# Quarter-weight sums on GpSimd, weight loads one pass ahead, norm squares added on VectorE, one list for the tail of the first feed-forward block

### What does this kernel compute?

```python
def ffn_sublayer(x, g_pre, g_post, shift, scale, gate, w_in, w_out):
    h = modulate(rmsnorm(x, g_pre), shift, scale)
    a, b = jnp.split(h @ w_in, 2, axis=-1)          # 1024 -> 2 x 2816
    y = (jax.nn.silu(a) * b) @ w_out                # 2816 -> 1024
    return x + MACARON_WEIGHT * gate[:, None, :] * rmsnorm(y, g_post)
# in the layer:
h_lat = ffn_sublayer(h_lat, ...); h_ctx = ffn_sublayer(h_ctx, ...)
a_lat = modulate(rmsnorm(h_lat, norm_pre[l, 1]), m_lat[3], m_lat[4])
a_ctx = modulate(rmsnorm(h_ctx, norm_pre[l, 1]), m_ctx[3], m_ctx[4])
... h @ p["w_in"] ...                               # projections of the token mixing
```

### Which lines change?

Four parts. (1) The loads of the two weight tiles are asked for one pass earlier, and some low parts and units of VectorE's list change places. (2) The four weight sums of a pass go from VectorE to GpSimd. (3) In the first four of the six norms VectorE adds the eight squared blocks into one, and TensorE makes one product with the ones instead of eight. (4) The projections at the tail (`kv`, `side`) are cut into single blocks `kq`, and one list spreads them between norm steps and the `own` columns; two of the buffers of the `own` weights move so that the fourth can be loaded earlier. In the prologue one norm root of ScalarE comes later, and the first product of the second matrix waits for its banks one by one.

```diff
 # (1) loads and order
         def first_sync(sp):
+            w1_load(sp, 2)
             ada_load(sp, 0)
...
                 unit_load(1)
-                if n + 1 < H:
-                    w1_load(sp, n + 1)
+                if n + 2 < H:
+                    w1_load(sp, n + 2)
 # VectorE, pass n
-                unit(0)
                 if n > 1:
                     s_low(dve, n, 3)
                     s_low(dve, n, 4)
+                unit(0)
...
                 c11(n)
+                if n > 1:
+                    s_low(dve, n, 5)
+                    s_low(dve, n, 6)
                 unit(1)
-                for e in (5, 6, 7):
-                    s_low(dve, n, e)
+                if n > 1:
+                    s_low(dve, n, 7)
                 if not value:
                     u_low(dve, n, 0)
                 if n + 1 < H:
-                    for i in range(4):
-                        s_sum(dve, n + 1, i)
+                    s_low(dve, n + 1, 0)
                 unit(2)
-                if n + 1 < H:
-                    s_low(dve, n + 1, 0)
...
-                unit(3)
                 u3(n)
                 c22(n)
+                unit(3)
...
+                else:
+                    for s in range(2):
+                        y_low(dve, s)
 # (2) sums on GpSimd
-        def s_sum(dve, n, i):
+        def s_sum(pool, n, i):
...
-            dve.tensor_tensor(comb[:, i], a, b, op).then_inc(s_comb, 1)
+            pool.tensor_tensor(comb[:, i], a, b, op).then_inc(s_comb, 1)
...
+        def first_pool(pool):
+            for n in range(1, H):
+                for i in range(4):
+                    s_sum(pool, n, i)
 # (3) squares
+        SUMMED = 4
...
+        def norm_accumulate(dve, q, n, k):
+            w = CHUNKS[q.steps[n][1]][1]
+            dve.wait_ge(q.squared, n * DK + k + 1)
+            if k >= 2:
+                dve.wait_ge(q.summed, n * (DK - 1) + k - 1)
+            acc = norm_sq(q, n, 0)[:, 0:w]
+            dve.tensor_tensor(acc, acc, norm_sq(q, n, k)[:, 0:w], ALU.add).then_inc(q.summed, 1)
...
+        def norm_total(pe, q, n):
+            w = CHUNKS[q.steps[n][1]][1]
+            norm_bank_claim(pe, q, n)
+            pe.wait_ge(q.summed, (n + 1) * (DK - 1))
+            pe.matmul(bank[:, norm_bank(q, n), 0:w], ones[:, :], norm_sq(q, n, 0)[:, 0:w], start=True,
+                      stop=True).then_inc(q.stat, 1)
 # (4) the tail
-        OW_AT = (138, 32, 36, 132)
+        OW_AT = ((138, 140), (32, 34), (36, 38), (191, 196))
...
-            order += [("kv", 0), *(("ev", (1, m)) for m in range(4, DK)), ("owl", OW_SLOTS - 1),
-                      *(("sq", (4, k)) for k in range(4, DK)), ("root", 4), ("side", 0), ("kvc", 0), ("kv", 2),
-                      ("side", 2)]
...
+            order += many("ow", 0, 1, 2, 3)
+            order += [("ev", (1, m)) for m in range(4, DK)]
+            for k in range(4):
+                order += [("sq", (4, 4 + k)), ("own", k)]
+            order += [("root", 4), *many("owl", *range(4, 8)), *many("tml", *range(4))]
+            parts = [("kq", (c, m, k)) for c in (0, 2) for m in range(2) for k in range(DK)]
...
+                if 2 <= k < DK + 2:
+                    order += [("kq", (1, m, k - 2)) for m in range(2)]
...
 # the start of the second matrix
             if s == 0:
                 pe.wait_ge(p1_s, H - 1)
-                pe.wait_ge(u_s, adds_before(H))
...
+                if s == 0:
+                    pe.wait_ge(u_s, adds_before(H - 1) + (1, 6, 6, 7)[i])
```

More of the change, by code:

```diff
@@ L197, in build @@
         ks_raw = put("ks_raw", [P, 4, BANK], F32, at=kb(189))
-        OW_AT = (138, 32, 36, 132)
-        ow_hi = [put(f"ow_hi{i}", [P, BANK], F32R, at=kb(OW_AT[i])) for i in range(OW_SLOTS)]
-        ow_lo = [put(f"ow_lo{i}", [P, BANK], F32R, at=kb(OW_AT[i] + 2)) for i in range(OW_SLOTS)]
-        raw = [put(f"raw{i}", [P, BANK], F32, at=kb(OW_AT[i] + 2)) for i in range(OW_SLOTS)]
+        OW_AT = ((138, 140), (32, 34), (36, 38), (191, 196))
+        ow_hi = [put(f"ow_hi{i}", [P, BANK], F32R, at=kb(OW_AT[i][0])) for i in range(OW_SLOTS)]
+        ow_lo = [put(f"ow_lo{i}", [P, BANK], F32R, at=kb(OW_AT[i][1])) for i in range(OW_SLOTS)]
+        raw = [put(f"raw{i}", [P, BANK], F32, at=kb(OW_AT[i][1])) for i in range(OW_SLOTS)]
         kvx = put("kvx", [P, TOK], F32, at=kb(189))
@@ L402, in __init__ @@
                     self.added = sem(f"{n}_added")
-                self.hi, self.lo, self.squared, self.stat, self.rooted, self.scaled = (
-                    sem(f"{n}_{x}") for x in ("hi", "lo", "squared", "stat", "rooted", "scaled"))
+                self.hi, self.lo, self.squared, self.summed, self.stat, self.rooted, self.scaled = (
+                    sem(f"{n}_{x}") for x in ("hi", "lo", "squared", "summed", "stat", "rooted", "scaled"))
             def posts(self):
@@ L410, in norm_bank, with norm_stats, norm_bank_claim @@
             return 6 + n % 2
+        SUMMED = 4
         def norm_sq(q, n, k):
+            if n < SUMMED and k == 0:
+                return q.room.rstd[:, n % 2]
             return sq_first[:, k] if n == 0 else q.room.sq[:, k % 2]
+        def norm_stats(n):
+            return n if n < SUMMED else SUMMED + (n - SUMMED) * DK
+        def norm_accumulate(dve, q, n, k):
[5 more added lines that the diff above has]
+            dve.tensor_tensor(acc, acc, norm_sq(q, n, k)[:, 0:w], ALU.add).then_inc(q.summed, 1)
+        def norm_bank_claim(pe, q, n):
+            if n >= 2:
+                pe.wait_ge(q.rooted, n - 1)
+            else:
+                claim_norm(pe, n)
+        def norm_total(pe, q, n):
[4 more added lines that the diff above has]
+                      stop=True).then_inc(q.stat, 1)
         def norm_sum(pe, q, n, k):
@@ L418, in norm_sum @@
             pe.wait_ge(q.squared, n * DK + k + 1)
[L419 to L422, removed]
+            if k == 0:
+                norm_bank_claim(pe, q, n)
             pe.matmul(bank[:, norm_bank(q, n), 0:w], ones[:, :], norm_sq(q, n, k)[:, 0:w], start=(k == 0),
@@ L432, in norm_square @@
                 act.wait_ge(q.added, q.posts().index(c) * DK + k + 1)
-            if n * DK + k >= 2 and n:
-                act.wait_ge(q.stat, n * DK + k - 1)
+            if n < SUMMED:
+                if k == 0 and n >= 2:
+                    act.wait_ge(q.scaled, (n - 1) * DK)
+                if k and n:
+                    act.wait_ge(q.summed, n * (DK - 1) + max(k - 2, 0))
+            elif n == SUMMED and k < 2:
+                act.wait_ge(q.summed, n * (DK - 1))
+            else:
+                act.wait_ge(q.stat, norm_stats(n) + k - 1)
             act.activation(norm_sq(q, n, k)[:, 0:CHUNKS[c][1]], res[c][:, k], ACT.Square).then_inc(q.squared, 1)
@@ L439, in norm_root @@
             w = CHUNKS[q.steps[n][1]][1]
-            act.wait_ge(q.stat, (n + 1) * DK)
+            act.wait_ge(q.stat, norm_stats(n + 1))
             if n >= 2:
@@ L641, in s_source @@
             return w1_raw[:, n % 2, tile, 4 * kh:4 * kh + 4]
-        def s_sum(dve, n, i):
+        def s_sum(pool, n, i):
             raw_ = w1_raw[:, n % 2]
             if i == 0:
-                dve.wait_ge(w1_in[n % 2], 32 * (n // 2 + 1))
+                pool.wait_ge(w1_in[n % 2], 32 * (n // 2 + 1))
                 if n > 1:
-                    dve.wait_ge(s_lo_s, entry(n, 0))
+                    pool.wait_ge(s_lo_s, entry(n, 0))
             if i >= 2:
-                dve.wait_ge(s_comb, 4 * (n - 1) + (1 if i == 2 else 3))
+                pool.wait_ge(s_comb, 4 * (n - 1) + (1 if i == 2 else 3))
             a, b, op = ((raw_[:, 1, 0:4], raw_[:, 1, 4:8], ALU.add), (raw_[:, 0, 0:4], raw_[:, 1, 0:4], ALU.subtract),
                         (comb[:, 0], raw_[:, 0, 0:4], ALU.subtract), (raw_[:, 0, 4:8], comb[:, 2], ALU.subtract))[i]
-            dve.tensor_tensor(comb[:, i], a, b, op).then_inc(s_comb, 1)
+            pool.tensor_tensor(comb[:, i], a, b, op).then_inc(s_comb, 1)
         def s_high(act, n, e):
@@ L829, in first_scalar @@
                     u_high(act, n - 1, 4)
+                if n == 1:
+                    for e in (5, 6, 7):
+                        s_high(act, n, e)
                 p1(n)
@@ L834, in first_scalar @@
                     u_high(act, n, 0)
-                for e in (5, 6, 7):
-                    s_high(act, n, e)
+                if n > 1:
+                    for e in (5, 6, 7):
+                        s_high(act, n, e)
+                if n == H - 1:
+                    for s in range(2):
+                        y_high(act, s)
                 if n == 7:
@@ L853, in first_scalar @@
                     u_high(act, n, 3)
-            for s in range(2):
-                y_high(act, s)
             u_high(act, H - 1, 4)
@@ L925, in first_vector @@
             s_low(dve, 1, 0)
-            for i in range(4):
-                s_sum(dve, 1, i)
             t_low(dve, 3)
@@ L952, in first_vector @@
                     s_low(dve, n, 4)
```

(146 more changed lines are left out.)

### What did one profiled run look like?

One profiled execution on the slowest core, in us unless ns is written; L12 is line 12 of the kernel. 1 busy time (PEld: TensorE's weight loads), 2 busy tenths in 40 slices (PEclk: granted clock), 3 DMA queues, 4 the chain that ended last, 5 costly groups with the idle time before them and its releaser, 6 DMA issues. The chain is left out here.

```text
span 1522.2 us, 17249 instructions; the slowest of 8 cores (1496.1 to 1522.2 us)
## 1 busy us (share of the span) xinstructions
PE 1351.6 (89%) x6606; PEld 1110.1 (73%) x6606; DVE 843.1 (55%) x1280; ACT 527.8 (35%) x819; POOL 29.7 (2%) x52
## 2 busy tenths in 40 slices
PE   4886988988988988987999998999779988878897
PEld 1475877877877877876888886887557867777785
DVE  2787577577577577676112124453552334646785
ACT  3473222223223223223111122442452234445674
POOL 0000000000000000000010000000002101000000
PEclk9997999999999999999999999999969989887899
DMA  8504455445444445446998877785140000224691
GB/s 277 173 1 152 139 166 166 152 144 157 156 155 159 158 154 158 159 152 215 288 328 260 256 215 225 227 265 167 64 132 13 1 14 1 109 85 192 228 360 63
DMA packets 93554, 246.85 MB, mean 162 GB/s; under 512 B 9888, under 2 KB 17952, under 8 KB 90528
## 3 DMA queue, kind: packets, MB, share of 16 engines
q1 hardware_dynamic: 93472, 245.74, 49.5%
HBM read 216.35 MB, written 29.36 MB: 161 GB/s over the span
## 5 line engine op out<-in xcount | busy, mean ns | idle before, releaser
L61 PE MATMUL bank<-b_hi,s_hi 128*128 128x512 f32 x620 | 247.6, 399 | 14.2 <-DVE s_lo L669 13.6
L62 PE MATMUL bank<-b_lo,s_hi 128*128 128x512 f32 x620 | 243.0, 392 | 0.0
L63 PE MATMUL bank<-b_hi,s_lo 128*128 128x512 f32 x620 | 242.3, 391 | 0.0
L61 PE MATMUL bank<-u_hi,w_hi 128*128 128x512 f32 (+1 forms) x528 | 197.0, 373 | 8.5 <-DVE w_lo L1089 6.2
L62 PE MATMUL bank<-u_lo,w_hi 128*128 128x512 f32 (+1 forms) x528 | 189.8, 360 | 0.0
L63 PE MATMUL bank<-u_hi,w_lo 128*128 128x512 f32 (+1 forms) x528 | 188.4, 357 | 0.0
L1089 DVE TENSOR_TENSOR w_lo<-w_raw,w_hi 128x512 fp32r<-128x512 f32 x88 | 60.6, 692 | 226.3 <-ACT w_hi L1083 226.2
L61 PE MATMUL bank<-bc_hi,s_hi 128*128 128x256 f32 x352 | 111.1, 316 | 47.2 <-DVE v L879 41.4
L61 PEld LDWEIGHTS bank<-b_hi,s_hi 128*128 128x128 f32 x620 | 117.7, 190 | 45.6 <-DVE s_lo L669 18.7
L348 DVE CUSTOM_DVE_ANT_0 ada_w<-ada_w,cond_context 128x1024 f32<-128x1024 f32 x80 | 97.8, 1222 | 67.9 <-DMA ada_w<-in_w_ada 67.9
L63 PEld LDWEIGHTS bank<-b_hi,s_lo 128*128 128x128 f32 x620 | 117.1, 189 | 25.0
(11 more groups left out here) (335 smaller groups left out, 2369.0 us busy)
## 6 DMA issues: line engine op xcount, KB each, us to landing
ada_w<-in_w_ada SPq DMA_DIRECT2D x80, 512.0 KB, 3.6
w_raw<-in_f_in SPq DMA_DIRECT2D x44, 512.0 KB, 5.6
w_raw<-in_f_out SPq DMA_DIRECT2D x88, 256.0 KB, 5.0
g_raw<-in_f_in SPq DMA_DIRECT2D x11, 2048.0 KB, 13.1
u_hi<-u_h SPq DMA_DIRECT2D x44, 384.0 KB, 4.3
u_lo<-u_l SPq DMA_DIRECT2D x44, 384.0 KB, 5.4
u_l<-v_r SPq DMA_DIRECT2D x55, 256.0 KB, 2.7
u_hi<-u_h SPq DMA_DIRECT2D x44, 256.0 KB, 3.2
```

Of the source, the lines that this page charges most:

```text
L61: pe.matmul(acc, w[0], x[0], start=start, stop=False)
L62: pe.matmul(acc, w[0], x[1], start=False, stop=False)
L63: return pe.matmul(acc, w[1], x[0], start=False, stop=stop)
```

### What were the times without the change?

| | |
|---|---|
| time, median of 3 | 1523.47 us |
| the profiled execution's own time | 1523.94 us |
| its span (slowest core, core 3) | 1522.2 us |
| spans of the 8 cores | 1496.1 to 1522.2 us |
| TensorE busy | 1351.6 us (89%) |
| VectorE busy | 843.1 us (55%) |
| ScalarE busy | 527.8 us (35%) |
| GpSimd busy | 29.7 us (2%) |
| DMA | 246.85 MB, mean 162 GB/s |

### What was expected?

TensorE was taken to set the time, below its full rate in the passes because of waits for VectorE and a lower clock. Gains of 42 + 12 + 19 + 10 = 83 us gave 1440 us, range 1410 to 1480.

### Faster or slower?

Faster: a run takes 6.4% less time than it did.

| | before | after |
|---|---|---|
| time, median | 1522.74 us | 1423.22 us (1422.49 to 1425.38) |
| ratio, 95% interval | | 0.9356 (0.9329 to 0.9383) |
| the profiled execution's own time | 1523.94 us | 1422.49 us |
| span, slowest core | 1522.2 us (core 3) | 1420.3 us (core 1) |
| spans of the 8 cores | 1496.1 to 1522.2 us | 1408.0 to 1420.3 us |

What follows compares the result with a forecast made beforehand.

Steps and rivals of the forecast that it cites:

- the term for the clock: In the passes, some 12 us back as the clock, 0.95 beside waits, comes nearer to the 1.00 without gaps.
- the waits: In the passes, some 42 us come back of TensorE's 55 us of waits, mostly for VectorE.
- GpSimd isn't late, and taking four sums off VectorE helps: In each pass, four 0.69 us sums leave VectorE; GpSimd needs about 1.29 us each, 5.2 of about 29 us.
- Seven of eight norm products less in four norms, 19 us: In two norms of either block width, seven blocks fewer give 21 us, of which 19 are counted.
- Start of the second matrix, square waits and tail, together 10 us: The square waits, the second matrix's start and the spread tail together give an estimated 10 us.
- The way to slower: GpSimd's reads hold VectorE 5.2 us per pass; 21 passes lose 50 us, norms return 19; about 1554 us; chance 0.05.

### Why was the prediction right, and which term it sized too small?

The forecast was 1440 us, 83 us less; measured were 1423 us, 99.5 us less. Direction and range held. Of the 16.5 us between forecast and result 12 are the term for the clock and 5 the waits. Main cause of the outcome: **the weight tiles of the first matrix arrive a pass earlier, so VectorE, which works in order, no longer stands for them, and TensorE no longer waits for VectorE.** With that one edit alone in the old kernel the time fell from 1523.8 to 1457.4 us, and the passes from 582.6 to 510.5 us (511.9 us with the whole change); VectorE's standing for the tiles at its first sum, 98.6 us in the kernel before, fell to 1.0 us.

- *TensorE sets the time and its waits in the passes go, 42 us back.* Right, a little small: its idle time in the passes fell by 46.9 us (51.5 to 4.7). In the old kernel VectorE stood 4.5 us for the tiles up to 359.4 us, then worked almost without a gap, and only at 374.5 us came to the result for which TensorE had waited 4.3 us, since 370.2 us. There were ten such waits.
- *The clock gives 12 us more.* This is the term that was mis-sized, by half: TensorE's busy time for the same products fell by 23.8 us (531.1 to 507.2), at a granted clock of 0.95 before and 0.99 after. The forecast's own rows had the size: five hundredths of some 530 busy us are an estimated 26 us. The loss sat in the products behind the waits. The clock around the wait at 370.2 us, then the context products of all passes, before and after:

```profile
370.00:372.00 2.00, 0.23 (x2) 0.00 (x0) 1.87 (x4) 0.63 (x1) 0.00 (x0) 1.00 0.49 82
372.00:374.00 2.00, 0.00 (x0) 0.00 (x0) 1.97 (x4) 0.11 (x1) 0.00 (x0) 0.77 0.93 364
374.00:376.00 2.00, 1.49 (x7) 1.49 (x8) 1.90 (x3) 2.00 (x5) 0.00 (x0) 0.50 0.53 199
376.00:378.00 2.00, 2.00 (x11) 2.00 (x11) 2.00 (x5) 0.57 (x2) 0.00 (x0) 0.50 0.38 142
380.00:382.00 2.00, 2.00 (x11) 1.64 (x10) 0.05 (x1) 1.16 (x2) 0.00 (x0) 1.00 0.94 352
```

```profile
L63 PE MATMUL bank<-bc_hi,s_lo 128*128 128x256 f32 x320 | 98.9, 309 | 0.0
L63 PE MATMUL bank<-bc_hi,s_lo 128*128 128x256 f32 x320 | 91.6, 286 | 0.0
```

The granted clock fell to half, 1.2 GHz, while TensorE waited, and was back at 2.4 GHz by 380 us. The 24 context products in between started every 0.21 us instead of every 0.12, a loss of 2.2 us; ten times that is an estimated 22 us, nearly the whole. All context products together fell from 299.4 to 275.4 us, and a 512-column product kept its 0.39 us.

- *GpSimd isn't late, and taking four sums off VectorE helps.* The first half held, the second did not: with the sums put back on VectorE and the loads early the kernel took 1424.5 us, no difference. In the old kernel, with late tiles, moving only the sums gave 30.8 us; then VectorE stands one piece of work later and has 2.8 us less to do in a pass, and no run separates the two. Early loads take away what the sums could gain.
- *Seven of eight norm products less in four norms, 19 us.* Right: the products saved are 21.4 us of TensorE (41.1 to 19.7), and with them back the kernel took 1441.9 us, 18.7 us more.
- *Start of the second matrix, square waits and tail, together 10 us.* Right as a sum only, and by luck. The start gave 6.3 us and the tail 18.1 us (its ten waits for `ow_lo`, 17.8 us, went; in all kernels with the new list this stretch takes 63.2 to 65.5 us, with the old one 81.8 to 82.6), but the second matrix, which should have got shorter by the 19 us of the norms, got shorter by 1.7 us. 99.5 less 70.7 and 18.7 leaves 10.
- *The way to slower: GpSimd's reads hold VectorE up.* They do: a dot product of 1.22 us took up to 2.31 us beside GpSimd, a low part of 0.69 us up to 1.79 us. Over the passes it adds about 17 us to the low parts (84 of 891 ns instead of 686) and 9 us to the units (80 of 1,331 instead of 1,222), about 1.2 us a pass. The forecast's way to slower had 5.2 us for it. VectorE had the room, busy 118 to 123 us of 160 and without a stand for the tiles, and nothing of it reaches the end: without the contention, the sums back on VectorE, the time was the same.

What ate the 17 us of the second matrix is settled in part. As means of the eight cores, TensorE's busy time in it fell by 15.2 us (335.0 to 319.8), but its idle time rose by 9.2 us (8.5 to 17.7). With eight norm products put back in every norm it was idle 16.7 us, so it is not the norms. With only the early loads, in the old order, it was idle 12.3 us, and with the loads alone put back to late in the changed kernel 17.2 us; so most of the rise comes with the new order of the work there, and in that order the loads make no difference. A part of the idle time is waiting for transfers. The waits for the activations rose from 0.9 to 4.2 us on the eight cores before to 5.0 to 13.9 us after, and with most of the activation transfers of the second half cut TensorE was idle 12.0 us and the kernel took 10.4 us less.

It looks tempting to blame the cores, which came closer together (spans of 1496 to 1522 us before, 1408 to 1420 after) and so may compete for the same memory. For the changed kernel this is not borne out: with late loads the cores began the second matrix 17 us apart instead of 6, and it took them 336.9 us in the mean against 337.5. In the old order the early loads brought the cores together and lengthened it by 3.4 us in the mean (343.6 to 347.0), which no run explains. Which edit of the order makes the idle time was not tried.

Reversing only the loads in the changed kernel cost 82.6 us, more than the 66.4 us that they gave alone. The gains of parts don't add: the new order of VectorE's list is made for tiles that are there, and with late tiles its passes took 599.4 us against 582.6 us in the old kernel, and against 546.6 us in the old kernel with the sums moved.

### What carries over to other kernels?

When an engine that works in order stands for a transfer, the price is what stands behind it in its list: look for the releaser of the releaser, and first move the load, which is one line, before moving work to another engine. Price a gap of TensorE together with the products behind it, and compare their pace with that of the same products where there is no gap: here that was worth 24 us beside 47 us of idle time. Where two edits attack the same wait, test each alone and each left out; here one was worth 66 to 83 us and the other nothing once the first was in.

### What did the runs show of the hardware?

GpSimd and VectorE slow each other while both read SBUF with two operands; adds of VectorE with one operand in PSUM are not slowed. In the trace with late loads, between 369.8 and 376.4 us, VectorE's low part took 1.23 us (0.69 alone), the dot product 2.31 us (1.22 alone) and an operation on two SBUF tiles 0.98 us (0.69 alone), while the adds with one operand in PSUM kept their 0.68 and 1.41 us for two; GpSimd's sums took 1.28 to 2.28 us. One case can be followed in full: the dot product began at 371.5 us, beside a sum, and ended 1.1 us late; the next sum, begun at 372.7 us, took 2.28 us, that is about the rest of the dot product (1.1 us) and then its own 1.28, with VectorE's PSUM adds beside it at full speed. The Trainium skill, "SBUF — State Buffer", section "SBUF: two separate sides", says that VectorE with two SBUF inputs and GpSimd share a port pair as an exclusive lock, held for a whole instruction. By that rule, the trace agrees: an operation that meets one of the other engine's takes its own time plus what is left of that one, as the 2.28 us show.

A sum of 128x512 took VectorE 0.69 us and GpSimd 1.29 us undisturbed. The Trainium skill, "Trainium Architecture — The Big Picture", section "The five engines, in one table", calls GpSimd twice as slow as VectorE for such streaming work; here it is 1.9 times without the contention and 2.3 to 2.6 with it (1,602 to 1,811 ns by 0.69 us).
